# Prompt attention with two heads in row halves, weights scaled before they are turned, values stationary, and z made transposed

## The chip, the cores and the metric

The kernel runs on one core of a Trainium2 chip, in one launch. The metric is the device time of an execution in microseconds (us); the time before is the median of three runs. TensorE multiplies, VectorE, ScalarE and GpSimd (POOL in the rows) work on elements, SyncE issues most of the DMAs.

## The reference

Two layers on a prompt of 512 tokens and 64 sample tokens (8 sequences of 8), width 1024, all in fp32. The first layer is a Conformer convolution mixer, the second native sparse attention with 16 heads of 64 in 4 key/value groups. What matters here is the prompt part of the second layer:

```python
h = x @ w_in                       # q, six kv streams, gates, z
s = einsum("bqgrd,bngd->bqgrn", q, kc) * scale ; o_cmp = softmax(s, mask) @ vc      # compressed keys
# selected blocks: 512 tokens are 8 blocks of 64, all are selected, so this is causal attention
o_sel = softmax(q @ k_sel * scale, causal) @ v_sel
# window of 512: causal attention again
o_win = softmax(q @ k_win * scale, causal) @ v_win
o = g0 * o_cmp + g1 * o_sel + g2 * o_win
y = (o.reshape(B, T, 1024) * silu(z)) @ w_out
```

The gates g0, g1, g2 are sigmoids of the projection, one for each token and head. The sample part attends over 2048 cached tokens in pages and follows later in the program.

## The kernel before, in words

The program is written by hand, engine by engine, with semaphores: each engine runs its list in order, `wait_ge` holds it, `then_inc` signals. SBUF is one tensor, `arena`, carved up by hand with `at(kib, n)`; PSUM is eight banks of 128 x 512. In the trace nearly every operand therefore is called arena or bank, and lines tell operations apart. An fp32 product leaves two records of TensorE, a transpose one.

The order of the program is: convolution layer; compression of the cached keys; projections of the second layer (kv, q, z, gates); the compressed branch of the prompt; the prompt's attention loop; the sample's attention; the output projection.

*Projections.* q is made transposed: the weights are stationary, 128 of their columns at a time, and the tokens move in two halves of 288 (L1688, into `qT`, channel pair m by token). ScalarE evacuates one half, VectorE the other. Pair m of 0 to 7 holds two heads: rows 0 to 63 the head of one group, rows 64 to 127 that of the next. z is made with tokens in the rows (`prompt_product`, L432, and for the sample tokens `sample_product`, L442, which puts even and odd k into the two column halves of the array, sums them on VectorE). ScalarE makes the sigmoid of z and VectorE multiplies it by z, into `zr`. The gates follow (L422). Of z's sample rows eight transposes are made for later (L1719).

*The attention loop.* A unit of `UNITS` is one head, one block i of 128 queries and one branch br (selected or window): n = (i + 1) x 128 keys. There are 128 units, 32 in each of four passes (a hardware loop of two, twice). For a unit TensorE makes the scores over 128 rows (L1782); the stationary operand is `qs`, which GpSimd fills (L787) with one head's rows of `qT` and zeros in the other half. VectorE adds the mask and takes the negated maximum in one custom operation (L1359), ScalarE the exponential with its sum (L1004), TensorE turns the weights (L1796), ScalarE copies them out (L1012), and TensorE multiplies with the turned weights stationary and 64 columns of values moving (L1806). VectorE makes one over the sum (L1346), times the gate (L1353), and adds the product to the token-major output `att` (L1368), which holds the compressed branch's part already.

*Behind the loop* VectorE multiplies `att` by `zr` (L1375), TensorE turns it by `transpose_tile` (L412), and ScalarE and VectorE copy it to `oT` (L401). SyncE waits for these (`oz_ready`, `oT_ps`) and then starts the loads of the sample's next keys (L616).

## Time and profile before

| | |
|---|---|
| median of three runs | 1585.61 us (1584.46 to 1587.10) |
| profiled execution, its own time | 1588.21 us |
| its span, first to last instruction | 1586.6 us |
| mean granted clock of TensorE | 0.958 |
| TensorE busy | 1448.8 us, 91% of the span |
| VectorE, ScalarE, GpSimd busy | 946.5, 354.4, 519.7 us |

Busy shares are means over stages with different limits, so the stage that is changed has to be read by itself. A granted clock of 1.00 is 2.4 GHz, 0.50 is 1.2 GHz. TensorE's records overlap: a stream's pace is read from start to start, not from their lengths.

### The profile page before, as it was taken

Reading aid. Unit: us, or ns where it says so; the run is one execution under the profiler, and the core shown is the slowest. Engines: PE = TensorE matmul, PEld = TensorE weight load, DVE = VectorE, ACT = ScalarE, POOL = GpSimd, SP = SyncE. Lnnn points to the kernel's source line nnn. Section 1 sums busy time; section 2 is a strip of 40 time slices with the busy share of each in tenths; the row PEclk is TensorE's granted clock in tenths of the full one; section 3 lists DMA queues with packets and bytes.
Section 4 is the critical chain, followed back from the end, with each engine's and each line's share of the span. In section 5 each row is a group of like instructions: output and inputs, shape, how many; then the busy total and the mean of one; then the engine's idle time right before and its main releaser. Section 6 shows DMA issues by size and latency. Waiting matters only on the chain.

```text
span 1586.6 us, 23308 instructions
## 1 busy us (share of the span) xinstructions
PE 1448.8 (91%) x7469; PEld 1016.4 (64%) x7469; DVE 946.5 (60%) x1998; ACT 354.4 (22%) x832; POOL 519.7 (33%) x626
## 2 busy tenths in 40 slices
PE   3999999998799979998999999879998979999897
PEld 3777777776544457877644764667787756666642
DVE  0799999999595488786411001256565754555435
ACT  1222211111230011111000001216675633333200
POOL 0366666674562158885000000030000034333100
PEclk9999999999899999999999999689999989999889
DMA  5133331355314145655022632011000056554611
GB/s 156 43 89 89 88 89 45 88 172 217 81 62 159 46 115 169 170 162 179 0 79 53 179 70 55 4 57 56 1 1 1 1 181 200 187 188 158 153 40 47
DMA packets 154668, 156.00 MB, mean 98 GB/s; under 512 B 46630, under 2 KB 131081, under 8 KB 154377
## 3 DMA queue, kind: packets, MB, share of 16 engines
q1 hardware_dynamic: 134470, 99.79, 21.5%
q0 software_dynamic: 16384, 50.35, 10.3%
q10 hardware_dynamic: 3720, 4.73, 0.9%
q8 instruction: 44, 0.72, 0.2%
q14 instruction: 50, 0.41, 0.1%
HBM read 148.02 MB, written 16.38 MB: 104 GB/s over the span
## 4 chain that ended last, share of the span: by engine, by line
PE 59%; DVE 20%; POOL 10%; issue 6%; DMA 2%; ACT 1%; POOLq 0%; SPq 0%; DVEq 0%; ACTq 0%
DVE bank L1101 13%; POOL arena L743 9%; PE bank L432 9%; PE bank L1521 8%; PE bank L1782 5%; PE bank L1806 4%; PE bank L1688 4%; PE bank L1569 4%; PE bank L1921 4%; PE bank L1588 3%; PE bank L1848 3%; PE bank L1892 3%; PE bank L1796 2%; PE bank L1869 2%; DMA arena<-in_x_sample_dram 1%
## 5 line engine op out<-in xcount | busy, mean ns | idle before, releaser
L1521 PE MATMUL bank<-arena 128*128 128x288 f32 x1536 | 381.3, 408 | 8.1 <-DVE arena L1086 8.1
L1521 PEld LDWEIGHTS bank<-arena 128*128 128x128 f32 x1536 | 290.4, 191 | 87.1 <-issue 9.4
L1101 DVE SCALAR_TENSOR_TENSOR bank<-arena,bank 128x512 f32<-128x512 f32 x448 | 296.4, 750 | 0.0
L743 POOL DMA_INDIRECT arena<-in_cache_kv_dram,arena x128 | 156.3, 1221 | 114.5 <-PE bank L1591 44.4
L432 PE MATMUL bank<-arena 128*128 128x512 f32 x320 | 140.0, 595 | 1.2 <-DVE arena L1249 1.1
L432 PEld LDWEIGHTS bank<-arena 128*128 128x128 f32 x320 | 60.0, 190 | 80.3 <-issue 78.9
L693 POOL TENSOR_TENSOR arena<-arena 128x248 f32<-128x248 f32 x128 | 82.1, 680 | 78.9 <-ACT arena L846 78.1
L809 POOL DMA_DIRECT2D arena<-in_cache_kv_dram x128 | 71.7, 560 | 98.5 <-issue 98.5
L1782 PE MATMUL bank<-arena 128*128 128x128 f32 (+3 forms) x256 | 100.1, 479 | 1.6 <-DVE arena L1319 1.6
L757 POOL MEMSET arena<- 128x1024 f32 x1 | 1.0, 952 | 295.3 <-ACT arena L982 295.3
L1174 DVE STREAM_TRANSPOSE arena<-arena 128x1024 f32<-128x1024 f32 x64 | 73.9, 1212 | 37.6 <-DMA arena<-in_cache_kv_dram,arena 37.6
L1806 PE MATMUL bank<-arena 128*128 128x64 f32 x640 | 86.7, 268 | 0.0
L1806 PEld LDWEIGHTS bank<-arena 128*128 128x128 f32 x640 | 82.6, 194 | 2.9 <-issue 0.6
L1892 PE MATMUL bank<-arena 128*128 128x512 f32 x160 | 78.3, 614 | 0.0
L700 POOL TENSOR_TENSOR arena<-arena 128x1024 f32<-128x1024 f32 (+1 forms) x64 | 76.3, 1192 | 5.0
L1004 ACT ACTIVATE arena<-bank,arena 128x128 f32<-128x128 f32 (+3 forms) x128 | 67.5, 528 | 46.2 <-DVE arena L1359 45.9
L1627 PE MATMUL bank<-arena 128*128 128x256 f32 x256 | 61.7, 397 | 10.8 <-DVE arena L1174 10.7
L1569 PE MATMUL bank<-arena 128*128 128x512 f32 x128 | 58.4, 616 | 11.1 <-issue 11.1
L1796 PEld LDWEIGHTS bank<-arena 128*128 128x128 f32 x320 | 41.9, 145 | 39.8 <-issue 21.8
L1796 PE MATMUL bank<-arena 128*128 128x128 f32 x320 | 58.2, 280 | 8.1 <-ACT arena L1004 8.1
L1359 DVE CUSTOM_DVE_ANT_0 bank<-bank,arena 128x128 f32<-128x128 f32 (+3 forms) x128 | 63.6, 501 | 0.8 <-DVE arena L1319 0.8
L1848 PE MATMUL bank<-arena 128*64 128x32 f32 (+2 forms) x1472 | 59.6, 235 | 4.4 <-DMA arena<-in_cache_kv_dram 4.4
(254 smaller groups left out, 2126.1 us busy)
## 6 DMA issues: line engine op xcount, KB each, us to landing
arena<-in_conv_w_in_dram SPq DMA_DIRECT2D x48, 512.0 KB, 5.3
arena<-in_cache_kv_dram SPq DMA_DIRECT2D x128, 128.0 KB, 2.5
arena<-in_cache_kv_dram POOLq DMA_DIRECT2D x128, 128.0 KB, 3.0
arena<-in_nsa_w_in_dram SPq DMA_DIRECT2D x64, 128.0 KB, 2.4
arena<-in_cache_win_dram SPq DMA_DIRECT2D x16, 512.0 KB, 4.3
out_dram<-in_cache_win_dram SPq DMA_DIRECT2D x1, 8064.0 KB
arena<-in_nsa_w_in_dram SPq DMA_DIRECT2D x24, 256.0 KB, 3.8
arena<-in_conv_w_out_dram SPq DMA_DIRECT2D x16, 256.0 KB, 6.2
```

The source lines that it names most:

```text
L432: ins = pe.matmul(bank[t][:, :], lhs(k, t), ring[:, k], start=k == 0, stop=k == KT - 1)
L693: ch.mark(pool.tensor_tensor(terms[:, :, n, 0:TAPS], ups[c][:, :, n:n + TAPS], pars[:, ct:ct + 1, 0:TAPS].broadcast_to([P, NB, TAPS]), ALU ...
L700: ch.link(pool.tensor_tensor(flat[:, :, 0:half], flat[:, :, 0:half], flat[:, :, half:2 * half], ALU.add))
L743: pool.indirect_dma_start(xc[b % 2][:, j, i], None, token_rows, bass.IndirectOffsetOnAxis(row_ids[:, col:col + 1], 0)).then_inc(xc_in[b % ...
L1101: ch.mark(dve.scalar_tensor_tensor(op if k == TAPS - 1 else part, src, w, part, ALU.mult, ALU.add))
L1521: last = pe.matmul(bank[pair + h][:, 0:HALF], w[:, k], xT[:, k, h * HALF:(h + 1) * HALF], start=k == 0, stop=k == KT - 1)
L1569: last = pe.matmul(bank[t][:, :], y[:, c, t * P:(t + 1) * P], ring[:, c % RING], start=c == 0, stop=c == CT - 1)
L1782: pe.matmul(bank[u % 3][:, 0:n], qs[c][:, g2, i * P:(i + 1) * P], ktp[:, br, gp, 0:n], start=True, stop=True).then_inc(u_sc, 1)
L1796: last = pe.transpose(bank[3 + u % 2][:, k * P:(k + 1) * P], prob[:, u % 3, k * P:(k + 1) * P], ident)
L1806: last = pe.matmul(bank[5 + v % 3][:, 0:HD], probT[:, v % 2, k * P:(k + 1) * P], kvr[:, k, col:col + HD], start=k == 0, stop=k == i)
L1848: last = pe.matmul(bank[5 + g // 2][o:o + HD, 0:32].rearrange("p (q r) -> p q r", q=TS), v[:, g * HD:(g + 1) * HD], rhs, start=n == 0 and ...
L1892: last = pe.matmul(s_bank[n][:, :], qb[:, c, g], ktb[n % 2][:, g], start=g == 0, stop=g == 1)
```

## The change

A unit is now a pair of heads (m, i, br), 64 in all, and the loop is written out. The two heads' scores come straight from `qT`, rows 0 to 63 and rows 64 to 127, each into its own bank, so GpSimd fills no `qs`. VectorE makes both maxima and ScalarE both exponentials; VectorE makes one over both sums and the gate product; then GpSimd multiplies each head's weights by its column (a new step). TensorE turns the scaled weights into banks 4 and 5, each of them single; ScalarE copies bank 4 out and VectorE bank 5. The values are the stationary operand, 64 columns a head, in the two column halves of the array, and the turned weights move. All products of a pair m, both branches and all four blocks, add up in one bank, which begins with the compressed branch's output (a product with the identity, L1738 of the new kernel). VectorE multiplies that bank by the transposed z into `oT`, once for each m. z is projected in the form of q, with ScalarE's Silu as its evacuation. What lay behind the loop is gone; SyncE, GpSimd and VectorE go on when `u_fo` has reached 8.

```diff
-UNITS = [(g2, i, br, c) for c in range(2) for g2 in range(2) for i in range(TP // P) for br in range(2)]
+UNITS = [(m, i, br) for m in range(8) for i in range(TP // P) for br in range(2)]
+NU = len(UNITS)
...
+        prob = at(66, 4 * 2 * 512).rearrange("p (c g n) -> p c g n", c=4, g=2)
+        probT = [[at(k, 512) for k in pair] for pair in ((82, 86), (186, 188))]
...
-            sp.wait_ge(oz_ready, 4)
-            sp.wait_ge(oT_ps, 4)
+            sp.wait_ge(u_fo, 8)
...
+            for u in range(NU):
+                n = (UNITS[u][1] + 1) * P
+                k = u % 4 * 2
+                pool.wait_ge(u_gs, u + 1)
+                for g2 in range(2):
+                    if u or g2:
+                        pool.wait_ge(u_sw, 2 * u + g2)
+                    pool.tensor_scalar(prob[:, u % 4, g2, 0:n], prob[:, u % 4, g2, 0:n], ust[:, 24 + k + g2:25 + k + g2], None,
+                                       ALU.mult).then_inc(u_sw, 1)
...
+                for r in range(GRP):
+                    for h in range(2):
+                        if r < GRP - 1 or h == 0:
+                            act.wait_ge(q_ps, it * 7 + (14 + 2 * r + h + 1))
+                        else:
+                            act.wait_ge(ring_used, it * RING + (CT + 6 * RING))
+                        act.activation(zT[:, bass.ds(it * 4 + r, 1), h * HALF:(h + 1) * HALF].rearrange("p m t -> p (m t)"),
+                                       bank[2 * r + h][:, 0:HALF], ACT.Silu).then_inc((q_ev_a, q_ev_v)[h], 1)
...
+            for u in range(NU + 2):
+                if u < NU:
+                    n = (UNITS[u][1] + 1) * P
+                    k = u % 4 * 2
+                    for g2 in range(2):
+                        act.wait_ge(u_mx, 2 * u + g2 + 1)
+                        if u >= 4:
+                            act.wait_ge(u_tp, 2 * (u - 4) + g2 + 1)
+                        act.activation(prob[:, u % 4, g2, 0:n], bank[u % 2 * 2 + g2][:, 0:n], ACT.Exp, scale=-1.0,
+                                       bias=ust[:, k + g2:k + g2 + 1], accum_out=ust[:, 8 + k + g2:9 + k + g2]).then_inc(u_ex, 1)
+                if u >= 2:
+                    v = u - 2
+                    n = (UNITS[v][1] + 1) * P
+                    act.wait_ge(u_tp, 2 * v + 1)
+                    if v >= 2:
+                        act.wait_ge(u_pv, v - 1)
+                    act.copy(probT[v % 2][0][:, 0:n], bank[4][:, 0:n]).then_inc(u_pt[0], 1)
...
+            for u in range(NU + 3):
+                if u < NU:
+                    n = (UNITS[u][1] + 1) * P
+                    k = u % 4 * 2
+                    for g2 in range(2):
+                        dve.wait_ge(u_sc, 2 * u + g2 + 1)
+                        b = bank[u % 2 * 2 + g2][:, 0:n]
+                        dve.tensor_tensor_reduce(b, b, wide[:, TP - n:TP], -1.0, BIG, ALU.add, ALU.min, ust[:, k + g2:k + g2 + 1]
+                                                 ).then_inc(u_mx, 1)
+                if 1 <= u <= NU:
+                    m, i, br = UNITS[u - 1]
+                    k = (u - 1) % 4 * 2
+                    head = m // GRP * 8 + m % GRP
+                    dve.wait_ge(u_ex, 2 * u)
+                    ch.link(dve.reciprocal(ust[:, 16 + k:18 + k], ust[:, 8 + k:10 + k]))
+                    dve.tensor_tensor(ust[:, 24 + k:26 + k], ust[:, 16 + k:18 + k], gates[:, i, head:head + 5:4, 1 + br], ALU.mult
+                                      ).then_inc(u_gs, 1)
+                if 2 <= u < NU + 2:
+                    v = u - 2
+                    n = (UNITS[v][1] + 1) * P
+                    dve.wait_ge(u_tp, 2 * v + 2)
+                    if v >= 2:
+                        dve.wait_ge(u_pv, v - 1)
+                    dve.tensor_copy(probT[v % 2][1][:, 0:n], bank[5][:, 0:n]).then_inc(u_pt[1], 1)
+                if u >= 10 and (u - 2) % 8 == 0:
+                    m = (u - 10) // 8
+                    dve.wait_ge(u_pv, 8 * m + 8)
+                    dve.tensor_tensor(oT[:, m, 0:TP], bank[6 + m % 2][:, :], zT[:, m, 0:TP], ALU.mult).then_inc(u_fo, 1)
...
-            with pe.Fori(0, 2) as it:
+            with pe.Fori(0, 4) as it:
...
-            pe.wait_ge(q_ev_a, 12)
-            pe.wait_ge(q_ev_v, 12)
-            with pe.Fori(0, 2) as it:
-                for k in range(KT):
-                    pe.wait_ge(ring_in[k], it * 32 + 176)
-                    prompt_product(pe, x_tile, k, lambda t: pe.wait_ge(zz_ev, it * 5 + (t + 1)), zz_ps)
-                    if k % PACK == PACK - 1:
-                        sample_product(pe, x_tile, k - PACK + 1, lambda t: pe.wait_ge(zz_ev, it * 5 + (t + 1)))
+            pe.wait_ge(q_ev_a, 20)
+            pe.wait_ge(q_ev_v, 20)
...
+            def scores(u):
+                m, i, br = UNITS[u]
+                n = (i + 1) * P
+                if u >= 2:
+                    pe.wait_ge(u_ex, 2 * u - 2)
+                for g2 in range(2):
+                    h = slice(g2 * HD, (g2 + 1) * HD)
+                    pe.matmul(bank[u % 2 * 2 + g2][:, 0:n], qT[h, m, i * P:(i + 1) * P], ktp[h, br, m // GRP, 0:n],
+                              start=True, stop=True).then_inc(u_sc, 1)
+            def turn(u):
+                i = UNITS[u][1]
+                for g2 in range(2):
+                    pe.wait_ge(u_sw, 2 * u + g2 + 1)
+                    if u:
+                        pe.wait_ge(u_pt[g2], u)
+                    for k in range(i + 1):
+                        last = pe.transpose(bank[4 + g2][:, k * P:(k + 1) * P], prob[:, u % 4, g2, k * P:(k + 1) * P], ident)
+                    last.then_inc(u_tp, 1)
+            def add_values(u):
+                m, i, br = UNITS[u]
+                out = bank[6 + m % 2]
+                if u % 8 == 0:
+                    if m >= 2:
+                        pe.wait_ge(u_fo, m - 1)
+                    for t in range(4):
+                        pe.matmul(out[:, t * P:(t + 1) * P], att[:, t, m].rearrange("p g d -> p (g d)"), ident,
+                                  start=t == 0, stop=False)
+                for g2 in range(2):
+                    pe.wait_ge(u_pt[g2], u + 1)
+                for k in range(i + 1):
+                    for g2 in range(2):
+                        col = (3 + 2 * br) * 256 + (m // GRP * 2 + g2) * HD
+                        last = pe.matmul(out[g2 * HD:(g2 + 1) * HD, i * P:(i + 1) * P], kvr[:, k, col:col + HD],
+                                         probT[u % 2][g2][:, k * P:(k + 1) * P], start=False, stop=br == 1 and i == 3 and k == i)
+                last.then_inc(u_pv, 1)
+            for u in range(NU + 3):
+                if u < NU:
+                    scores(u)
+                if 2 <= u < NU + 2:
+                    turn(u - 2)
+                if u >= 3:
+                    add_values(u - 3)
+            pe.wait_ge(u_fo, 8)
...
```

On TensorE, in the loop, where the block's size grows to 512 keys, stands before (one head; x counts instructions of a row):

```order
L1782 MATMUL bank<-arena 128x512
L1792 REGISTER_ALU
L1796 MATMUL bank<-arena 128x128 x3
L1806 MATMUL bank<-arena 128x64 x2
L1782 MATMUL bank<-arena 128x512
L1792 REGISTER_ALU
L1796 MATMUL bank<-arena 128x128 x3
L1806 MATMUL bank<-arena 128x64 x3
```

and in the changed kernel, at the same sizes:

```order
L1718 MATMUL bank<-arena 128x512 x2
L1728 MATMUL bank<-arena 128x128 x6
L1745 MATMUL bank<-arena 64x128 x4
L1718 MATMUL bank<-arena 128x512 x2
L1728 MATMUL bank<-arena 128x128 x6
L1745 MATMUL bank<-arena 64x128 x6
L1718 MATMUL bank<-arena 128x128 x2
L1728 MATMUL bank<-arena 128x128 x8
L1745 MATMUL bank<-arena 64x128 x6
```

One score product became two, the transposes and the value products of two heads stand together, and the value products have 64 output rows and 128 moving columns. The scores of unit u, the turning of unit u-2 and the values of unit u-3 follow each other (before: u+2, u, u-1).

On VectorE one unit of the loop before, between two masked maxima (L1359, in the listing the row with its accumulator behind it):

```order
L1359 ISA bank,arena<-bank,arena 128x384
L1359 ISA arena 128x1
L1362 REGISTER_ALU
L1367 REGISTER_ALU
L1368 SCALAR_TENSOR_TENSOR arena<-bank,arena 128x64
L1345 REGISTER_ALU
L1346 RECIPROCAL arena<-arena 128x1
L1348 REGISTER_ALU
L1352 REGISTER_ALU
L1353 ISA
L1353 TENSOR_TENSOR arena<-arena 128x1
```

and in the changed kernel one pair of heads:

```order
L1307 ISA bank,arena<-bank,arena 128x512
L1307 ISA arena 128x1
L1307 ISA bank,arena<-bank,arena 128x512
L1307 ISA arena 128x1
L1314 RECIPROCAL arena<-arena 128x2
L1315 TENSOR_TENSOR arena<-arena 128x2
L1323 COPY arena<-bank 128x384
```

The accumulation of 64 columns (L1368) and the register arithmetic are gone, reciprocal and gate product serve two heads, and a copy of a turned bank (L1323) has come in behind them, ahead of the next pair's maxima.

## Rows read from the trace of the kernel before

**Rows 1.** The page: the span and part 1, busy time of the engines.

```profile
span 1586.6 us, 23308 instructions
...
PE 1448.8 (91%) x7469; PEld 1016.4 (64%) x7469; DVE 946.5 (60%) x1998; ACT 354.4 (22%) x832; POOL 519.7 (33%) x626
```

**Rows 2.** Windows: start to end, length, busy of each engine, clock, DMA.

```profile
1070.50:1263.50 193.00, 184.21 (x1216) 149.52 (x1216) 120.43 (x652) 126.07 (x384) 7.43 (x13) 0.96 0.04 12
1165.40:1212.50 47.10, 46.60 (x325) 38.62 (x325) 30.77 (x169) 31.90 (x97) 2.45 (x4) 1.00 0.01 2
...
1263.50:1271.70 8.20, 4.15 (x33) 3.47 (x33) 7.28 (x11) 2.35 (x4) 0.74 (x3) 1.00 0.00 1
1006.30:1021.80 15.50, 15.50 (x72) 14.11 (x72) 0.00 (x0) 0.84 (x4) 0.00 (x0) 0.53 0.00 1
1329.80:1410.80 81.00, 73.64 (x827) 52.65 (x827) 44.28 (x141) 28.10 (x59) 27.76 (x53) 0.98 0.58 192
```

**Rows 3.** Timeline of TensorE in the attention loop: start, length, instruction.

```profile
1139.84 1.08 PE L1782 MATMUL bank<-arena 128*128 128x512 f32 x2
1140.75 0.49 PE L1796 MATMUL bank<-arena 128*128 128x128 f32 x3
...
1141.69 0.44 PE L1782 MATMUL bank<-arena 128*128 128x128 f32 x2
1141.97 0.60 PE L1796 MATMUL bank<-arena 128*128 128x128 f32 x4
1142.41 0.78 PE L1806 MATMUL bank<-arena 128*128 128x64 f32 x6
1143.03 0.33 PE L1782 MATMUL bank<-arena 128*128 128x128 f32 x1
```

**Rows 4.** Chain that ended last, projection stage: start, length, what.

```profile
876.24 62.33 PE bank L1688 x256
...
939.62 13.99 PE bank L432 x32
953.62 1.87 PE bank L442 x8
...
1006.28 15.54 PE bank L422 x72
```

**Rows 5.** Timeline, all engines, one head's chain at 512 columns.

```profile
1150.82 1.08 PE L1782 MATMUL bank<-arena 128*128 128x512 f32 x2
...
1152.13 0.70 DVE L1359 CUSTOM_DVE_ANT_0 bank<-bank,arena 128x512 f32<-128x512 f32 x1
...
1152.75 0.14 DVE L1359 DVE_READ_ACCUMULATOR2_ANT arena<- 128x1 f32 x1
...
1152.92 0.69 ACT L1004 ACTIVATE arena<-bank,arena 128x512 f32<-128x512 f32 x1 [0.18 <-DVE arena L1359]
...
1153.27 0.15 DVE L1346 RECIPROCAL arena<-arena 128x1 f32<-128x1 f32 x1
...
1153.60 0.57 ACT L1012 COPY arena<-bank 128x512 f32<-128x512 f32 x1
1153.65 0.16 DVE L1353 TENSOR_TENSOR arena<-arena 128x1 f32<-128x1 f32 x1 [0.23 <-DVE arena L1346]
```

**Rows 6.** Groups of GpSimd by shape: busy, mean ns | idle before.

```profile
L700 POOL TENSOR_TENSOR arena<-arena 128x512 f32<-128x512 f32 x16 | 20.2, 1261 | 1.3
...
L787 POOL COPY arena<-arena 64x512 f32 x16 | 9.8, 613 | 131.8 <-PE bank L1782 130.9 <-POOL arena L778 0.4
...
L797 POOL COPY arena<-arena 128x256 f32 x4 | 1.6, 402 | 22.9 <-PE bank L1892 22.9
```

**Rows 7.** Timeline behind the attention loop.

```profile
1263.58 4.63 DVE L1375 TENSOR_TENSOR arena<-arena 128x1024 f32<-128x1024 f32 x4
...
1268.95 1.94 PE L412 MATMUL bank<-arena 128*128 128x128 f32 x16 [1.87 <-DVE arena L401]
...
1271.88 0.38 SPq L616 DMA_DIRECT2D arena<-in_cache_kv_dram  x1
```

More of the change, by code:

```diff
@@ L343, in build_program @@
         u_tp = sem("u_tp")
-        u_pt = sem("u_pt")
+        u_gs = sem("u_gs")
+        u_sw = sem("u_sw")
+        u_pt = [sem(f"u_pt{g}") for g in range(2)]
         u_pv = sem("u_pv")
         u_fo = sem("u_fo")
-        qs_ready = sem("qs_ready")
-        oz_ready = sem("oz_ready")
-        oT_ps = sem("oT_ps")
         e_sc = sem("e_sc")
@@ L366, in build_program @@
         e_oz = sem("e_oz")
-        oT_ev = [sem(f"oT_ev{w}") for w in range(2)]
         x1_ev = [sem(f"x1_ev{w}") for w in range(2)]
@@ L977, in _ @@
                 act.copy(ktp[:, n // 2, n % 2], bank[4 + n][:, :]).then_inc(kt_ev_a, 1)
[L978 to L979 removed]
+            act.copy(zts, zT[:, :, TP:TOK]).then_inc(kt_ev_a, 1)
             for st_ in range(2):
@@ L1716, in _ @@
                 last = pe.transpose(bank[0][:, n * 64:(n + 1) * 64], kvr[0:64, 4, col:col + P], ident[0:64, 0:64])
-            last.then_inc(kt_ps, 1)
-            for m in range(8):
-                last = pe.transpose(bank[1][:, m * 64:(m + 1) * 64], zr[0:64, 4, m * P:(m + 1) * P], ident[0:64, 0:64])
             last.then_inc(kt_ps, 1)
```

165 lines of the change are left out of this document (6 added, 159 removed).

## The prediction

> **What bounds the kernel now.** I read the page first [rows 1]: TensorE is busy 91% of a span of 1586.6 us, VectorE 60%. The profiled execution took 1588.2 us, so 1.6 us lie around its span, and it stands 2.6 us above the median of 1585.6; the sum below is made against 1588.2 and then moved by 2.6. Next I cut the span by stage [rows 2]. The change touches three neighbouring pieces. The attention loop over 128 units (one head, one block of 128 queries, one branch) runs from 1070.5 to 1263.5, 193.0 us, with TensorE busy 184.2 of them, VectorE 120.4, ScalarE 126.1 and GpSimd 7.4. Behind it lie 8.2 us in which VectorE multiplies by z and TensorE turns the result. Ahead of it the z projection ends in a small gates projection whose 15.5 us run at a granted clock of 0.53. All lie one behind the other on the chain that ended last, so what a stage loses, the kernel loses.
>
> Then I read in the timeline what TensorE does inside the loop [rows 3], from start to start. A score product of 512 columns takes 0.91 us, one of 128 columns 0.28; four transposes take 0.44 us, 0.11 each; a values product leaves two records, and six records take 0.62 us. One loop pass of 32 units has 8 of each size (k = 1 to 4 tiles): scores 8 x (0.28 + 0.49 + 0.70 + 0.91) = 19.0 (the middle two on the line between the ends), 80 transposes 8.8, 160 value records 16.5, in all 44.3 us. The pass measured 47.1 [rows 2]: 6% is waiting. TensorE's own work sets this loop.
>
> **The change, part by part.** *Scores.* Today each head multiplies over 128 rows of which 64 are zeros. Afterwards two heads lie in the two halves of the rows, into two banks. If the halves run together, one pair costs what one head costs now. I price columns by the projection: 256 records of 288 columns in 62.33 us [rows 4], 0.243 each, which is 0.432 for 512 and 0.108 for 128. A pair over k tiles takes two record times, 0.216 k. With k of 2.5 in the mean and 64 units: 34.6 us; one after the other 69.1. No row of this trace has products in row halves. The nearest is the sample's product in column halves [rows 4]: 8 records of 512 columns take 1.87 us, 0.234 each, where the full array needs 0.437 (13.99 for 32). So halves do overlap, and I take 34.6.
>
> *Values.* They become stationary, 64 columns for each head, and the transposed weights move, 128 columns, two heads in column halves: 160 pairs of two record times, 160 x 0.216 = 34.6 us. Column halves are what the rows show. Today it is 640 x 0.103 = 66 us.
>
> *Transposes and added products.* The 320 transposes stay, 35.2 us. New are 32 products of the compressed branch's output with the identity, 64 records x 0.108 = 6.9 us; they replace the 32 transposes behind the loop.
>
> *Changes of shape.* Each unit now goes from row halves to the full array to column halves: three switches. The projection runs 32 full records in 13.99 us and 8 in halves in 1.87 [rows 4], together 15.86; 36 record times of 0.432 are 15.55; the rest, 0.3 us, holds two switches and a semaphore. I take 0.12 for one: 3 x 64 x 0.12 = 23.0 us.
>
> TensorE's sum is 34.6 + 34.6 + 35.2 + 6.9 + 23.0 = 134.3 us, against 177 (4 x 44.3) now.
>
> *The other engines.* VectorE: two masked maxima of 0.62 us at 512 columns (start to the read of its accumulator, [rows 5]) and 0.22 at 128 by the same slope of a column, 0.42 in the mean; reciprocal to end of the gate product 0.54; a copy out of a turned bank 0.41 (priced as the maximum, the one operation of that size on VectorE that reads a bank). That is 1.8 us a unit, 115 in all, plus 8 products by z. It loses 128 small accumulations. ScalarE: two exponentials (0.68 to its next start at 512, [rows 5]) and one copy, some 90 us. Both stay below TensorE's 134, but VectorE no longer by much, and at k = 1 it is above it: 0.44 + 0.54 + 0.22 = 1.2 us against 0.65 + 0.36 = 1.0.
>
> *GpSimd* gets a new step in the middle: each head's weights times a column before they are turned. The trace has no such operation on it. Copies took 0.402 us at 256 and 0.613 at 512 columns, a two-operand product 1.261 at 512 [rows 6]. One operand is read and one written, so it is nearer to the copy: 0.61 and 0.40, some 0.46 in the mean, 58 us in all. The bound from above is the two-operand row; from below the copy's own time. The Trainium skill (GPSIMD Engine Reference, section 3.1) gives 769 ns for a good one-input loop over 512 elements; by that the stage would be some 5 us longer, an estimate.
>
> *Waiting.* The ring is longer now. For k = 4, from a pair's start [rows 5]: 1.31 to the first maximum, 0.62 to the second, 0.79 to its exponential, 0.8 for that (0.68 and a hand-over), 0.54 for the gate, 1.22 for GpSimd: 5.3 us, and TensorE turns that unit two units later, after 2 x 2.95 us of its own work. That holds. Two places are tight. ScalarE's copy of unit u-2 is queued behind both exponentials of unit u, and the next turn waits for it, since banks 4 and 5 are single: 1.31 + 0.62 + 0.79 + 0.68 + 0.57 = 4.0 us after the start of a pair, where TensorE has 3.9 us of other work (pair, turning, values, pair). And at k = 1 and 2 the fixed parts weigh more than TensorE's 1.0 and 1.66 us. Today's loop waits 6%. Zero would give 134, 25% 168. I take 12%, between today's and the far end because only a few of eight units are tight: 151 us.
>
> *Loop.* The program is written out instead of looped, so the restarts with their half-clock stretches go (they are in today's 193.0, not in my sum). Nothing is added for them.
>
> *Behind the loop* [rows 7]: from 1263.58 VectorE multiplies 4.63 us, TensorE turns until after 1270, and the loads of the next keys start at 1271.88; 8.2 us. Afterwards one product of 512 columns, 0.7 us and a hand-over, 1.0 in all, and the same loads wait for it. Gain 7.2.
>
> *The z projection* takes the form of the query projection, 62.33 us [rows 4]. Today it starts at 939.62, and TensorE goes on with 72 of the 80 gate records at 1006.28, 66.7 us later, since it waits for VectorE's products. Afterwards it waits for one evacuation by ScalarE, 0.7 us, with 0.5 for the hand-over between the loops. The 8 gate records that were done ahead come back at 15.5 / 72 = 0.215 each, 1.7 us. So 66.7 becomes 62.3 + 1.2 + 1.7 = 65.2: gain 1.5. The eight z transposes lay beside VectorE's work: nothing.
>
> Sum: 193.0 - 151 = 42.0, with 7.2 and 1.5 that is 50.7. 1588.2 - 50.7 = 1537.5, and against the median **1535 us**.
>
> **The rivals.** *The row halves don't run together.* Then TensorE has 34.6 us more, 169; VectorE is farther off and waiting shrinks to some 4%, 175 us, 24 more than forecast: 1559. For it: no row shows row halves; against it: column halves overlap. *GpSimd pays the two-operand price*: 0.40 to 1.26 us, 0.83 in the mean, 0.75 more a unit; with half of it exposed 24 us: 1559. *Switches cost more*: if the array has to empty first, a switch waits until the record before it has ended. Two score records of 512 columns last 1.08 us in all, but transposes start 0.91 behind their start, and four transposes last 0.60 where the next work starts at 0.44 [rows 3]; 0.16 to 0.17 is hidden today and would be seen, on top of a start. At 0.25 each 192 switches cost 25 us more: 1560. The Trainium skill (TensorEngine Tiling (Array Packing), Key Properties) says that changing the tiling mode drains TensorE; by it this rival is the rule for every switch, and by the projection's row most of it is not paid. *Better than forecast*: waiting at today's 6% (143), and the gates projection keeping the full clock. Today its 15.5 us at 0.53 follow a pause of TensorE that gets shorter; at the full clock it would take 8. That makes -8 and -8: 1519.
>
> *Slower:* TensorE's clock falls. The clock fell in today's trace after TensorE had paused (the loop has 0.96 in all, its third pass 1.00), and the new loop has more and shorter pauses on three hand-overs. At 1.2 GHz the 134 us become 268. The gain of 50.7 is used up when 38% of TensorE's work (50.7 of 134) runs at that level; if all does, the kernel ends at 1669, and at half of it at 1602. Against it: between 1329.8 and 1410.8 TensorE is busy 73.6 of 81 us, full of short pauses, at 0.98 [rows 2].
>
> **Numbers.** Forecast 0.52 (own range 1526 to 1545); row halves 0.11; GpSimd 0.11; switches 0.05; better 0.16; clock 0.05. The range is 1516 to 1565: it leaves out the clock case, half of the worst mixtures of two rivals and what lies below the better case. About 0.2%, 3 us, is what a measurement can tell from no change. Faster 0.94, same 0.01, slower 0.05.
>
> **What would show it.** The loop's length should be near 151 us with TensorE's clock at 0.95 or more; a pair of scores of 512 columns should take about 0.9 to 1.0 us from the first record to the transposes behind it, and its two heads' records should start together (1.8 us if they don't); value records in twos, 0.11 us per record time; GpSimd's product at 512 columns 0.6 us (1.3 if the rival holds); waits of TensorE on ScalarE's copy and on GpSimd, some 15 us. Behind the loop the key loads should start within 1.5 us of the last values product. The prediction is wrong if VectorE or ScalarE is found busy without a break, or if the stages before 939 or behind the loop change their length.

## The result and the profile after

The changed kernel takes 1579.78 us (median of 7 runs, 1577.33 to 1580.46); beside it the kernel before took 1584.46 (7 runs, 1582.94 to 1587.10). The ratio is 0.9962, with a 95% interval from 0.9949 to 0.9975. Forecast were 1535 us and a range of 1516 to 1565. The sign came as forecast; of the 50 us there are 5, and they don't come from the loop, which was to give 42: it got longer.

The page of the changed kernel, profiled at a span of 1578.1 us (beside [rows 1]):

```profile
span 1578.1 us, 22202 instructions
...
PE 1417.9 (90%) x7589; PEld 979.8 (62%) x7589; DVE 919.8 (58%) x1780; ACT 318.0 (20%) x769; POOL 645.9 (41%) x734
```

TensorE, VectorE and ScalarE have less to do by 31, 27 and 36 us. GpSimd has 126 us more. Windows over the z projection, the gates projection, the attention loop and what is behind it, and the waits inside the loop (windows as in [rows 2]; waits: who waits, for whom, us, times, longest):

```profile
876.12:1001.16 125.04, 124.40 (x512) 97.20 (x513) 3.66 (x8) 9.95 (x25) 0.00 (x0) 1.00 0.38 94
1001.10:1016.50 15.40, 15.07 (x80) 13.80 (x80) 0.00 (x0) 2.31 (x6) 0.00 (x0) 0.63 0.01 3
1064.60:1263.20 198.60, 159.18 (x1280) 95.16 (x1280) 109.40 (x456) 92.51 (x320) 138.91 (x128) 0.98 0.04 12
...
1263.20:1264.80 1.60, 0.29 (x2) 0.32 (x3) 0.75 (x3) 0.00 (x0) 0.79 (x3) 1.00 0.00 0
```

```profile
ACT arena L987 <- DVE arena L1307: 102.6, 63, 5.2
PEld bank L1728 <- POOL arena L775: 72.1, 91, 1.3
POOL arena L775 <- DVE arena L1315: 50.0, 41, 5.6
DVE bank L1307 <- PE bank L1718: 49.4, 55, 2.6
PE bank L1728 <- POOL arena L775: 37.4, 67, 1.0
```

The loop takes 198.6 us, where it took 193.0 and 151 were forecast. Among TensorE's own waits one stands out: its transposes (L1728) stand idle 37.4 us, 67 times, for GpSimd's product (L775). That product by shape, a group for each row (busy us, mean ns | idle before it), to be set against [rows 6]:

```profile
L775 POOL TENSOR_SCALAR arena<-arena 128x512 f32<-128x512 f32 x32 | 50.1, 1565 | 5.2 <-DVE arena L1315 2.4 <-POOL arena L775 1.3
L775 POOL TENSOR_SCALAR arena<-arena 128x384 f32<-128x384 f32 x32 | 39.8, 1245 | 12.0 <-DVE arena L1315 9.1 <-POOL arena L775 1.3
L775 POOL TENSOR_SCALAR arena<-arena 128x256 f32<-128x256 f32 x32 | 29.6, 925 | 19.0 <-DVE arena L1315 17.5
L775 POOL TENSOR_SCALAR arena<-arena 128x128 f32<-128x128 f32 x32 | 19.4, 606 | 23.6 <-DVE arena L1315 21.0 <-POOL arena L775 1.2
```

1565 ns at 512 columns, where the forecast had 610 and its dearer rival 1261; 138.9 us in all against 58. And one place of the timeline (start, length, instruction):

```profile
1102.89 1.13 PE L1718 MATMUL bank<-arena 64*128 64x512 f32 x4
...
1106.90 0.70 DVE L1307 CUSTOM_DVE_ANT_0 bank<-bank,arena 128x512 f32<-128x512 f32 x1 [0.76 <-PE bank L1718]
...
1108.37 0.16 DVE L1315 TENSOR_TENSOR arena<-arena 128x2 f32<-128x2 f32 x1
...
1108.62 3.22 POOL L775 TENSOR_SCALAR arena<-arena 128x512 f32<-128x512 f32 x2 [0.28 <-DVE arena L1315]
...
1110.24 0.66 PE L1728 MATMUL bank<-arena 128*128 128x128 f32 x4
...
1111.90 0.66 PE L1728 MATMUL bank<-arena 128*128 128x128 f32 x4 [1.00 <-POOL arena L775]
1112.01 1.56 POOL L775 TENSOR_SCALAR arena<-arena 128x512 f32<-128x512 f32 x1 [0.17 <-POOL arena L775]
```

The scores of a unit start at 1102.89. VectorE makes its factors behind the maxima of the next unit (the first of these at 1106.90); they are ready at 1108.53. GpSimd needs 3.22 us for both heads; TensorE turns head 0 at 1110.24 and head 1 at 1111.90, with a whole us of nothing between. The next product starts 0.17 us after the one before it ended, held by GpSimd's wait for itself. But note the sum: GpSimd is busy 138.9 of 198.6 us and itself waits 50. It is not full, which left open whether its price or its place was at fault.

The pieces: the loop starts 5.9 us earlier (1064.6 against 1070.5), is 5.6 longer, and the stage behind it is 6.8 shorter (the key loads start at 1264.80, 1.6 us behind the loop's window; before 8.4, [rows 7]). The rest of the 8.5 us between the two spans, 1.4, lies further on.

### The profile page after: what moved, and what is told of

Same layout as the page of the kernel before. It is cut to its first block, busy times and chain, and to the rows that moved or that the text cites. A ratio compares the mean times of both kernels' runs of the same rounds, so it can differ in the third digit from the quotient of the medians.

```text
span 1578.1 us, 22202 instructions
## 1 busy us (share of the span) xinstructions
PE 1417.9 (90%) x7589; PEld 979.8 (62%) x7589; DVE 919.8 (58%) x1780; ACT 318.0 (20%) x769; POOL 645.9 (41%) x734
## 4 chain that ended last, share of the span: by engine, by line
PE 51%; DVE 22%; POOL 16%; issue 6%; DMA 2%; ACT 1%; POOLq 0%; SPq 0%; DVEq 0%; ACTq 0%
DVE bank L1082 13%; POOL arena L735 9%; PE bank L1471 8%; PE bank L1638 8%; POOL arena L775 6%; PE bank L425 5%; PE bank L1519 4%; PE bank L1862 4%; PE bank L1538 3%; PE bank L1789 3%; PE bank L1833 3%; PE bank L1810 2%; DVE bank L1307 1%; PE bank L1718 1%; DMA arena<-in_x_sample_dram 1%
## 5 line engine op out<-in xcount | busy, mean ns | idle before, releaser
L1471 PE MATMUL bank<-arena 128*128 128x288 f32 x1536 | 381.8, 408 | 8.1 <-DVE arena L1067 8.1
L1471 PEld LDWEIGHTS bank<-arena 128*128 128x128 f32 x1536 | 290.7, 191 | 87.2 <-issue 9.4
L775 POOL TENSOR_SCALAR arena<-arena 128x128 f32<-128x128 f32 (+3 forms) x128 | 138.9, 1085 | 59.7 <-DVE arena L1315 50.0
L1638 PE MATMUL bank<-arena 128*128 128x288 f32 x512 | 124.4, 406 | 1.1 <-DVE arena L1222 1.1
L1638 PEld LDWEIGHTS bank<-arena 128*128 128x128 f32 x512 | 97.2, 190 | 28.0 <-issue 1.2
L1728 PE MATMUL bank<-arena 128*128 128x128 f32 x320 | 60.8, 296 | 37.8 <-POOL arena L775 37.4
L1307 DVE CUSTOM_DVE_ANT_0 bank<-bank,arena 128x128 f32<-128x128 f32 (+3 forms) x128 | 60.7, 516 | 49.5 <-PE bank L1718 49.4
L425 PE MATMUL bank<-arena 128*128 128x512 f32 x192 | 84.0, 595 | 0.1
L1728 PEld LDWEIGHTS bank<-arena 128*128 128x128 f32 x320 | 33.9, 141 | 80.4 <-POOL arena L775 72.1
L1833 PE MATMUL bank<-arena 128*128 128x512 f32 x160 | 78.4, 615 | 0.0
L1519 PE MATMUL bank<-arena 128*128 128x512 f32 x128 | 58.7, 618 | 11.1 <-issue 11.1
L425 PEld LDWEIGHTS bank<-arena 128*128 128x128 f32 x192 | 36.0, 190 | 47.6 <-issue 47.1
```

The costliest lines, as they stand in the source:

```text
L425: ins = pe.matmul(bank[t][:, :], lhs(k, t), ring[:, k], start=k == 0, stop=k == KT - 1)
L775: pool.tensor_scalar(prob[:, u % 4, g2, 0:n], prob[:, u % 4, g2, 0:n], ust[:, 24 + k + g2:25 + k + g2], None, ALU.mult).then_inc(u_sw, 1)
L1307: dve.tensor_tensor_reduce(b, b, wide[:, TP - n:TP], -1.0, BIG, ALU.add, ALU.min, ust[:, k + g2:k + g2 + 1]).then_inc(u_mx, 1)
L1471: last = pe.matmul(bank[pair + h][:, 0:HALF], w[:, k], xT[:, k, h * HALF:(h + 1) * HALF], start=k == 0, stop=k == KT - 1)
L1519: last = pe.matmul(bank[t][:, :], y[:, c, t * P:(t + 1) * P], ring[:, c % RING], start=c == 0, stop=c == CT - 1)
L1638: last = pe.matmul(bank[2 * r + h][:, 0:HALF], ring[:, k, r * P:(r + 1) * P], xT[:, k, h * HALF:(h + 1) * HALF], start=k == 0, stop=k == K ...
```

## The experiments

Loop is the window from the first score to the end of the last values product. Each median stands with its ratio to the kernel before that ran on the same chip; the medians of the kernel before lay between 1583.2 and 1586.8 us, so small differences between rows are read by the loop or the ratio. "No scaling" or "nobody" means that the kernel leaves the scaling out.

| run | who scales, and how | loop, us | kernel, us | ratio, 95% |
|---|---|---|---|---|
| changed kernel | GpSimd | 198.6 | 1579.8 | 0.9962 [0.9949, 0.9975] |
| e_copy | GpSimd, a copy (no scaling) | 159.5 | 1541.1 | 0.9707 [0.9690, 0.9723] |
| e_noscale | nobody (no scaling) | 159.3 | 1540.3 | 0.9715 [0.9691, 0.9739] |
| e_split | VectorE, GpSimd | 163.2 | 1547.8 | 0.9753 [0.9728, 0.9778] |
| e_bcast | GpSimd, broadcast form | 169.5 | 1552.8 | 0.9801 [0.9786, 0.9816] |
| e_bsplit | VectorE, GpSimd broadcast | 176.8 | 1557.8 | 0.9837 [0.9822, 0.9853] |
| e_vector | VectorE | 162.1 | 1544.7 | 0.9757 [0.9739, 0.9776] |
| e_vact | ScalarE, VectorE | 168.9 | 1552.1 | 0.9785 [0.9763, 0.9807] |
| e_skew | GpSimd, one unit later | 171.5 | 1552.4 | 0.9778 [0.9746, 0.9810] |
| e_nowait | GpSimd, no wait for itself | 191.0 | 1572.6 | 0.9913 [0.9882, 0.9944] |
| e_sknowait | GpSimd, both | 162.7 | 1545.1 | 0.9747 [0.9719, 0.9775] |
| e_vskew | VectorE, one unit later | 163.4 | 1545.3 | 0.9734 [0.9707, 0.9762] |
| e_onehalf | nobody, scores unpaired | 193.4 | 1575.0 | 0.9950 [0.9932, 0.9968] |

**Is it GpSimd's step?** Three kernels take it away or halve it.

```
e_copy      pool.tensor_copy(prob[...], prob[...])            # for tensor_scalar
e_noscale   -  the step;  turn(): pe.wait_ge(u_gs, u + 1)     # for u_sw
e_split     head 0: dve.tensor_scalar(...) behind the gate product; head 1: GpSimd
```

> GpSimd copies the 512 columns onto themselves in place of scaling them (the scaling is left out); all waits stay. Theory A (the loop is held by the price of GpSimd's instruction): if the copy takes 0.61 us at 512 columns as the prediction had it, GpSimd is busy about 60 us in the loop, the loop takes 150 to 165 us instead of 198 and the kernel 1532 to 1548. Theory B (the ring of waits or TensorE's own work holds the loop near 190 and GpSimd only fills it): the loop stays at 185 or more, the kernel at 1568 or more. Theory C (contention with VectorE): the copy takes 1.2 us or more at 512 too and little changes.

> GpSimd does nothing in the loop and the transposes wait for the factors themselves (the scaling is left out). This measures what TensorE and the rest of the ring need. Theory A: the loop takes 145 to 157 us (the predicted TensorE sum of 134 and some 10% of waits), the kernel 1528 to 1540. Theory B: 185 or more, the kernel 1568 or more.

> Head 0 of each pair is scaled by VectorE, head 1 by GpSimd; nothing is left out. Theory A: GpSimd has 64 products of 1.085 us on average, 69 us; VectorE gets 64 of about 0.38, 24 us, and comes to 130; neither is the bound, so the loop takes 155 to 168 us and the kernel 1538 to 1552, faster than both kernels. Theory B: the loop stays above 185 and the kernel above 1568. Theory C: GpSimd's product gets slower or faster with what VectorE does, away from 1.565 at 512 columns by over 10%.

With a copy in the same place, and every wait kept, GpSimd's busy time in the loop is 58.3 us (the forecast's 58) and the loop 159.5:

```profile
1064.90:1224.40 159.50, 147.43 (x1280) 95.95 (x1280) 108.27 (x455) 92.52 (x320) 58.30 (x128) 0.98 0.05 15
```

```profile
1063.40:1222.70 159.30, 147.29 (x1280) 95.86 (x1280) 107.89 (x456) 92.37 (x320) 0.00 (x0) 0.98 0.05 15
```

The second row is the loop without the step. The two kernels are the same within their intervals, so a step of the forecast's price is free, and theory B (the ring holds the loop near 190) is dead. Split over two engines, with nothing left out, the kernel takes 1547.8: faster than the kernel before and than the changed one. The loop of e_noscale lies just above theory A's interval (159.3 against 145 to 157); the array's changes of shape below answer for that. Theory C has a point too: GpSimd's product at 512 columns rose by 11% in e_split, to 1744 ns.

**What does the instruction cost by itself?** Operations of 128x512 in a stretch where GpSimd is idle.

> Single operations of 128x512 are timed on GpSimd in the stretch of the z projection, where GpSimd has nothing else to do; the loop itself is that of the changed kernel. The scaling in the loop of the changed kernel took 1.565 us at 512 columns, where the prediction had 0.61. Theory A (this is the instruction's own price): the product with a column of factors takes 1.5 to 1.6 us here too, alone, and as long beside twelve products and eight two-operand operations of VectorE; the plain copy takes about 0.6 to 0.9. Theory C (it is slow because VectorE works in the same memory): alone it takes at most 1.0 us, beside VectorE 1.5 or more. Also timed: a factor given as a constant, a product written elsewhere, a two-operand product, a product with a broadcast column, 64 partitions instead of 128, and the same product on VectorE (expected 0.45 us by the row of 520 columns) and on ScalarE (expected 0.6 to 0.7 by the row of the exponential). Whole time that of the changed kernel, 1580, within 0.2%.

Groups of GpSimd in that kernel (L752 product with a column of factors, L753 with a constant, L754 written elsewhere, L755 copy, L756 two operands, L757 column broadcast as second operand, L758 64 partitions; L761 the product beside VectorE):

```profile
L761 POOL TENSOR_SCALAR arena<-arena 128x512 f32<-128x512 f32 x9 | 14.7, 1632 | 15.5 <-DVE arena L1249 14.8
L752 POOL TENSOR_SCALAR arena<-arena 128x512 f32<-128x512 f32 x2 | 3.1, 1571 | 0.2
L754 POOL TENSOR_SCALAR arena<-arena 128x512 f32<-128x512 f32 x2 | 3.1, 1562 | 0.2
L758 POOL TENSOR_SCALAR arena<-arena 64x512 f32<-64x512 f32 x2 | 3.1, 1557 | 0.2
L753 POOL TENSOR_SCALAR arena<-arena 128x512 f32<-128x512 f32 x2 | 3.0, 1489 | 0.2
L756 POOL TENSOR_TENSOR arena<-arena 128x512 f32<-128x512 f32 x2 | 2.5, 1270 | 0.2
L757 POOL TENSOR_TENSOR arena<-arena 128x512 f32<-128x512 f32 x2 | 2.1, 1041 | 0.2
L755 POOL COPY arena<-arena 128x512 f32<-128x512 f32 x2 | 1.2, 610 | 0.1
```

1571 ns with nothing beside it: the price is the instruction's own, and theory C (VectorE makes it slow) falls; beside VectorE's work the same product takes 1632. The form that reads one tensor is dearer than the one that reads two, and writing the same product as a two-operand one with a broadcast column saves a third. The measurement decides against the 769 ns that the forecast quotes. ScalarE's product took 0.72 us at 512 columns. The kernel took 1577.7 us in its one run, so the operations at the side cost nothing.

**Price or place?** The cheaper form, alone and split, and VectorE for both heads:

```
e_bcast    pool.tensor_tensor(p, p, ust[...].broadcast_to([P, n]), ALU.mult)
e_bsplit   the same for head 1, dve.tensor_scalar for head 0
e_vector   dve.tensor_scalar for both, behind the gate product
```

> GpSimd's product is written as a two-operand product with the column of factors broadcast, nothing else changes and nothing is left out. That form took 1.041 us at 512 columns beside idle engines, against 1.571 for the form in the changed kernel. With a fixed part of 0.3 us it would be 0.76 on average, 97 us for 128 and some 110 with the steps between them, well under the 159 us that the loop took without any scaling. Theory A (the instruction's own price holds the loop): loop 160 to 168 us, kernel 1541 to 1550, over 30 us faster than the changed kernel. Rival D (GpSimd's place in the ring matters more than its sum: the two products of a unit stand one after the other before the second head's transposes): the loop stays at 170 or more, the kernel at 1552 or more.

> Head 0 scaled by VectorE, head 1 by GpSimd in the broadcast form. Nothing is left out. Theory A: GpSimd about 49 us, VectorE 130; the loop is then held by TensorE alone, 160 to 163 us, the kernel 1541 to 1547, as the kernel without scaling within 0.3%. Rival D: the two products now run side by side, so this beats the broadcast form on GpSimd alone by 8 us or more. Theory A alone gives a difference of at most 4 us.

> VectorE scales both heads in the form with a column of factors, GpSimd does nothing in the loop. Nothing is left out. VectorE's product took 0.488 us at 512 columns in the loop with head 0 on VectorE; 128 of about 0.37 on average are 47 us, so VectorE comes to 108 + 47 = 155 us of a loop that needs 159 without it. If sums alone count the loop takes 162 to 168 us and the kernel 1543 to 1550. If VectorE's order (each product stands ahead of the next unit's mask step and of the copy of the transposes) costs waits, 172 to 185 us and 1553 to 1566.

The loop of e_bcast, 169.5, lies between the two theories, its kernel, 1552.8, where rival D had it: GpSimd's sum was 92.1 us of 169.5, and still 10 us were lost against no scaling. e_bsplit went the wrong way. It has the smallest load on GpSimd, 46.0 us, and is 10 us slower than e_split, which loads it with 79.8. VectorE's sum in the loop is what rose, from 129.1 to 161.8 of 176.8 us. The timeline of e_bsplit tells why:

```profile
1149.49 1.37 DVE L1319 TENSOR_SCALAR arena<-arena 128x512 f32<-128x512 f32 x1
1149.53 1.04 POOL L775 TENSOR_TENSOR arena<-arena 128x512 f32<-128x512 f32 x1 [1.56 <-DVE arena L1315]
```

Both are released by the same factor; GpSimd takes its usual 1.04 us, VectorE 1.37 instead of 0.49. Over the loop VectorE's products of 512 columns had a mean of 1365 ns here; in e_split, beside the slower form of GpSimd, 488, and there it was GpSimd's that grew, from 1565 to 1744. In e_vector, with no GpSimd beside it, 484. The Trainium skill (SBUF — State Buffer, Who interferes with whom) describes a pair of ports that VectorE's two-port modes and GpSimd share, of which whoever issues first holds the whole instruction long. e_bsplit agrees in that VectorE ends only after GpSimd has (1150.86 against 1150.57), but not in the order: VectorE's record starts first (1149.49 against 1149.53). e_split doesn't agree in that there neither side waited out the other's instruction. Why GpSimd's two forms differ in this is open.

e_vector has no such neighbour. VectorE comes to 145.2 us of 162.1 and the kernel to 1544.7, 35 us less than the changed kernel.

> Pairs of operations of 128x512 on VectorE and GpSimd side by side in the stretch of the z projection; the loop is that of the changed kernel. VectorE's product with a column of factors took 0.488 us beside no two-operand product of GpSimd and 1.365 in the loop with GpSimd's broadcast product. Theory C2 (the two exclude each other while VectorE runs its fast form and GpSimd a two-operand product): VectorE's product takes 1.0 us or more beside GpSimd's broadcast product and 0.48 before GpSimd starts. Beside GpSimd's plain copy it is expected between 0.5 and 0.8. VectorE's two-operand product beside GpSimd's: no difference from 0.69 if only the fast form is hindered. Whole time 1580 within 0.3%.

Groups of VectorE in that kernel: L1257 is its product alone, L1260 the same beside GpSimd's broadcast products (GpSimd from 942.0 to 951.6 us), L1263 beside its copies (951.7 to 963.7; the first of the eight still met the last broadcast product), L1266 a two-operand product beside the rest of these copies and the first of GpSimd's two-operand products.

```profile
L1260 DVE TENSOR_SCALAR arena<-arena 128x512 f32<-128x512 f32 x8 | 8.5, 1062 | 0.4 <-DVE arena L1257 0.2
L1266 DVE TENSOR_TENSOR arena<-arena 128x512 f32<-128x512 f32 x8 | 8.4, 1048 | 0.4
L1263 DVE TENSOR_SCALAR arena<-arena 128x512 f32<-128x512 f32 x8 | 6.0, 753 | 0.4
L1257 DVE TENSOR_SCALAR arena<-arena 128x512 f32<-128x512 f32 x4 | 1.9, 486 | 0.1
```

486 ns alone, 1062 beside the broadcast product, 753 beside the copy: theory C2 holds. Its last part does not. VectorE's two-operand product took 1048 mostly beside GpSimd's copies, where the same form takes 692 in the mask stage of this kernel, so not only the product with a column is hindered. What two two-operand products do to each other was hardly measured, since VectorE ran ahead. The kernel took 1579.8 us in its one run.

**Slack.** One more unit between scores and transposes, one wait less on GpSimd, then both:

```
e_skew       turn(u - 2), add_values(u - 3)  ->  turn(u - 3), add_values(u - 4)
e_nowait     then_inc((u_sw, u_sv)[g2], 1);  -  pool.wait_ge(u_sw, 2 * u + g2)
e_sknowait   both;   e_vskew: e_vector with turn(u - 3)
```

> The changed kernel with its slow product on GpSimd, but the transposes and all behind them come one unit later (three units behind the scores instead of two). Nothing is left out and no instruction is added. In the changed kernel GpSimd was busy 138.9 of 198.6 us, so its sum alone does not fill the loop. Rival D (what counts is the time from the scores to the transposes, and GpSimd's two products lie in it): with one more unit of slack GpSimd can work through the long and the short units evenly; the loop falls to its sum and the steps between its products, 160 to 172 us, and the kernel to 1541 to 1555. Theory A in its plain form (the loop goes at GpSimd's pace whatever the order): the loop stays at 188 or more and the kernel at 1568 or more.

> The changed kernel with a semaphore for each head, so that GpSimd doesn't wait for its own last product before the next one. Nothing is left out. By the records 0.10 to 0.17 us lie between two products. If that wait costs what it shows, the loop loses about 0.1 us for each of the products that are exposed, 6 to 16 us of 198, kernel 1564 to 1574. If the gap is the engine's own (it goes from one instruction to the next no faster), nothing changes, within 0.3% of 1580.

> The changed kernel with its slow product on GpSimd for both heads, with one more unit between scores and transposes and without GpSimd's wait for its own last product. Nothing is left out. If the remaining 12 us of the loop (171 against 159) are GpSimd's own sum with its steps (138.9 and 32 of waits, 13 of them between its products), the loop falls to 160 to 166 and the kernel to 1541 to 1547, and the slow instruction costs next to nothing. If they are the ring's, loop 169 to 171 and kernel 1550 to 1553.

> VectorE scales both heads and the transposes come one unit later. Nothing is left out. VectorE's sum is 155 us, TensorE's busy time 147 of a loop of 162. If the remaining waits are the ring's, one more unit of slack takes most of them: loop 152 to 158 us, kernel 1535 to 1541, the fastest. If VectorE is then the bound with its steps between instructions, the loop stays at 160 to 163 and the kernel at 1543 to 1546.

```profile
1063.80:1235.30 171.50, 150.65 (x1280) 95.52 (x1280) 110.02 (x456) 92.62 (x320) 138.87 (x128) 0.98 0.04 14
```

```profile
1064.70:1227.40 162.70, 149.03 (x1280) 95.68 (x1280) 108.30 (x455) 92.49 (x320) 136.19 (x128) 0.98 0.05 15
```

The first row is e_skew, the second e_sknowait. GpSimd does the same 139 and 136 us of the same slow instruction as in the changed kernel, and the loop is 27 and 36 us shorter. So it was the place: rival D holds, and theory A in its plain form falls. In e_sknowait the timeline has eight products of GpSimd without a gap, of 384 and 512 columns though the row names the first only, and TensorE's transposes run beside them:

```profile
1135.13 11.06 POOL L774 TENSOR_SCALAR arena<-arena 128x384 f32<-128x384 f32 x8 [0.65 <-DVE arena L1315]
```

e_nowait alone is worth 7.6 us of loop, the last step of e_sknowait 8.8. Skewing VectorE's version gains nothing (163.4 against 162.1, the second case of the expectation). TensorE still stands idle 14 us in e_sknowait and 15 in e_vskew, about as in e_noscale (12), so what is left is not cured by slack.

ScalarE as the second engine was the last question of the balance:

```
e_vact   act.activation(v0, v0, ACT.Copy, scale=ust[...])   # head 0, behind both exponentials
```

> ScalarE scales head 0, VectorE head 1. Nothing is left out. ScalarE has 92 us and gets 64 products of 0.39 (128 columns) to 0.72 us (512), about 36, so 128 in all; VectorE 108 + 24 = 132. Both lie below TensorE's 147 and there is no GpSimd beside them. If sums count: loop 159 to 162, kernel 1540 to 1544, as fast as VectorE alone (1544.7) or up to 4 faster. If ScalarE's order costs (the product stands ahead of the next copy of the transposes, which then waits for VectorE's factors): loop 166 to 176, kernel 1548 to 1558.

The sums lie as forecast (ScalarE 121.2, VectorE 129.1 us), the loop takes 168.9, the second case: TensorE's loads wait 46.0 us for ScalarE's product and its transposes 18.8 for ScalarE's copy. Load alone again says nothing.

**TensorE's own sum.** Two heads forced onto the same rows, and a probe of the array's changes.

```
e_onehalf   h = slice(0, HD)   # in scores(), for slice(g2 * HD, (g2 + 1) * HD)
e_switch    before scores(16): 24 whole products, 12 pairs in row halves, 1 whole,
            12 pairs in column halves, 1 whole, then alternating, all of 128 columns
```

> As the kernel without scaling, but the scores of both heads are taken from rows 0 to 63 (head 1's scores are replaced by head 0's), so that the two products can't run side by side. The same instructions, columns and row counts. If the row halves did pair before, each pair costs one more product: 0.85 us at 512 columns and 0.53 on average, 34 us over 64 pairs; with TensorE at 147 of 159 us nearly all of it shows: loop 185 to 196, kernel 1565 to 1578. If they did not pair, loop 159 to 161 and kernel 1540.

> The kernel in which VectorE scales, with a probe on TensorE ahead of the scores of unit 16, at the full clock: products of 128 columns with the whole array, with row halves in pairs and with column halves in pairs, twelve of each kind in a row and then alternating. The prediction took 0.108 us for a record time and 0.12 for each change between the kinds. Theory E (the 8 us by which the loop without scaling, 159, exceeds the forecast of 151 are dearer changes): a change costs 0.14 to 0.20 us. Rival F (the changes cost 0.12 and the 8 us are waits of the ring): 0.10 to 0.13. By the starts of the groups in the loop without scaling: a group of n transposes takes 0.11 n + 0.13, a group of n value records 0.055 n + 0.15, two scores of 128 columns at least 0.42 where the columns need 0.22. The probe lengthens the kernel by some 35 us.

In e_onehalf a pair of 512 columns goes from 1.06 us to 1.91 until the transposes start, one product of 512 columns (0.85) more: row halves do run side by side. The loop rose by 34.1 us as expected, but not for that reason alone: TensorE's busy time rose by 44 us. Its idle time fell from 12.0 to 1.7 us, and the half clock at the loop's start went on longer and cost about as much. Window 1075 to 1090 of e_onehalf and of e_noscale:

```profile
1075.00:1090.00 15.00, 15.00 (x46) 7.19 (x46) 5.90 (x21) 5.13 (x15) 0.00 (x0) 0.50 0.01 2
```

```profile
1075.00:1090.00 15.00, 14.26 (x135) 9.75 (x136) 10.58 (x46) 8.86 (x30) 0.00 (x0) 1.00 0.01 2
```

The probe of e_switch (timeline of TensorE; L1707 whole array, L1712 row halves, L1716 column halves; two records for each product):

```profile
1101.18 5.62 PE L1707 MATMUL bank<-arena 128*128 128x128 f32 x48
1106.73 2.95 PE L1712 MATMUL bank<-arena 64*128 64x128 f32 x48
1109.61 0.49 PE L1707 MATMUL bank<-arena 128*128 128x128 f32 x2
1110.03 2.84 PE L1716 MATMUL bank<-arena 128*64 128x128 f32 x48
1112.80 0.49 PE L1707 MATMUL bank<-arena 128*128 128x128 f32 x2
1113.22 0.49 PE L1712 MATMUL bank<-arena 64*128 64x128 f32 x4
1113.64 0.49 PE L1707 MATMUL bank<-arena 128*128 128x128 f32 x2
...
1123.30 0.44 PE L1716 MATMUL bank<-arena 128*64 128x128 f32 x4
1123.67 0.49 PE L1707 MATMUL bank<-arena 128*128 128x128 f32 x2
```

From start to start: 12 pairs in row halves and the change behind them take 2.88 us, one pair with its change 0.42. So a pair costs 2.46 / 11 = 0.224, what one whole product costs ((5.55 - 0.42) / 23 = 0.223), and a change 0.20. Column halves: 2.77 for 12, 0.37 for one, so 0.218 and 0.15. Whole to halves: 0.42 - 0.22 = 0.20. In the loop without scaling (e_noscale: L1708 scores, L1718 transposes, L1735 values, L1305 factors) stand:

```profile
1134.12 1.13 PE L1708 MATMUL bank<-arena 64*128 64x512 f32 x4
...
1135.18 0.87 PE L1718 MATMUL bank<-arena 128*128 128x128 f32 x6
...
1135.98 0.66 PE L1735 MATMUL bank<-arena 128*64 128x128 f32 x8
...
1139.19 0.16 DVE L1305 TENSOR_TENSOR arena<-arena 128x2 f32<-128x2 f32 x1
...
1139.61 0.49 PE L1708 MATMUL bank<-arena 64*128 64x128 f32 x4
```

The group of six transposes took 0.80 from its start to the next, 0.15 more than 6 x 0.109. A unit has three changes, 0.20 behind the scores, 0.15 behind the transposes (behind a whole product the probe has 0.20), 0.15 behind the values: 0.50, 32 us over 64 units, where the forecast had 23.0. Theory E holds, rival F falls. (This kernel took 1586.9 us in its one run, 42 more than e_vector, where some 35 were expected.)

## Why the prediction was wrong

It named the gain that was to be had, and e_noscale and e_vector show it; a step that it priced as free took nearly all of it back. The sign was luck: the loop got 5.6 us longer, and the 5 us of gain come from the stages ahead of it and behind it. By its own steps:

- **GpSimd's product** is the step that failed: "one operand is read and one written, so it is nearer to the copy", 0.46 us in the mean, 58 us. It measured 1.085 and 138.9. At 512 columns its 1565 ns lie above even the bound that was to hold from above (1261, the two-operand row of [rows 6]), so the rival of 1559 did not cover it either. The number of operands was no guide. The Trainium skill's best case of 769 ns for 512 elements (GPSIMD Engine Reference, section 3.1), quoted in the forecast, is half of the 1565 ns that the trace shows.
- **Waiting.** A second step of the forecast was wrong, though alone it would have cost nothing. For k = 4 it has a unit's factors ready 4.1 us after the pair's start (5.3 - 1.22). But VectorE makes them only behind the next unit's maxima: 5.6 us in the changed kernel (1102.89 to 1108.53) and 5.2 even without scaling (1134.12 to 1139.35, e_noscale). TensorE is through with its other work 5.9 us after the pair's start, as forecast (1134.12 to 1139.61 in the same lines, and 0.42 for the short pair of scores that starts there). Two copies still fit in, as e_copy shows; the two slow products don't. They end at 1111.84, 9.0 us after the start. The delay is handed on: the next unit's scores stand behind the late transposes, and its maxima wait for them (49.4 us in the loop). With the broadcast form two products would end 5.2 + 2.1 = 7.3 us after the start, and e_bcast lost 10 us. One more unit of slack takes 27 of the 39 us back; with GpSimd's wait for itself gone as well it is 36. The other tight place, ScalarE's copy, cost 9.5 us in the loop without scaling, which was in the 12%. GpSimd's wait for its own last product, 0.10 to 0.17 us each, was not in the forecast; on the path it costs 8 us.
- **Switches**: 0.12 each assumed, 0.15 to 0.20 measured, 9 us in all, where the rival had 25. With it the sum is 143. The 159.3 us of e_noscale lie 16 above that, and the forecast's 12% were 17. Of the 16, TensorE's idle time is 12.0; the rest is busy time above the sum, some of it in the loop's first 12 us, at a granted clock of 0.72. The dearer switches alone make the forecast 1544. That e_vector and e_sknowait came out at 1544.7 and 1545.1 is luck in part: their loops took 3 us more than the 159, and the stages ahead of the loop gained some 4 more than forecast.
- **Scores in row halves** run together (34.6 us for the pairs: right). **Values** by twos in 0.109 us: right. **Clock**: 0.98 in the loop, no fall. (The changed kernel's VectorE and ScalarE sums, 109.4 and 92.5 us, lie near the forecast's 115 and 90.)
- **Behind the loop**: gain 6.8, forecast 7.2; the loads start 1.6 us behind the loop, where 1.5 was the most.
- **z projection**: forecast 1.5; the next stage starts 5.7 us earlier (1016.53 against 1022.19). The hand-over of 1.1 us ahead of the z products went, since query and z products are one loop now; the hand-over to the gates took 0.6 instead of 1.2; and 80 gate records took 15.1 us where 17.2 were put in, at a granted clock of 0.63 instead of 0.53.

By pieces: 198.6 - 151 = 47.6 us more in the loop, of which 39.3 are GpSimd's step in its place (198.6 - 159.3) and 8.3 the dearer changes; 0.4 more behind it; 4.2 and 1.4 less ahead and further on. That is 42.4, from 1537.5 to the 1579.8 of the profiled execution. The 2.6 us by which the profiled execution of before stood above its median did not recur. What is shown is that the price alone would not have done it (e_sknowait) nor the place alone (e_copy); it took both.

## What to carry to other kernels

When an operation that an engine has not run in the trace enters a ring, price it by the same instruction or not at all: the copy and the two-operand product bounded nothing here, and the range has to reach to where the ring breaks. Put the price into the ring's slack, not into the engine's sum: here an engine busy 70% of the time cost 39 us, and the same work with one more unit of slack and one wait less cost 3. VectorE and GpSimd on neighbouring steps slowed each other here (VectorE's 488 ns became 1365, or GpSimd's 1565 became 1744), and neither split beat VectorE alone; try the step on VectorE alone before splitting it.

## What was not expected of the hardware

- GpSimd's product with one factor for each partition costs 0.29 us and 2.50 ns for each column (606, 925, 1245, 1565 ns), the same for 64 partitions (1557) and nearly for a constant (1489); a copy 610, a two-operand product 1270, with a broadcast column 1041, all at 512 columns.
- VectorE's product with a column of factors, 0.49 us alone at 512 columns, took 1.37 beside GpSimd's broadcast product (e_bsplit) and 0.80 beside a row of GpSimd's slow ones (e_prices), but 0.49 beside a single one (e_split).
- A change between whole array, row halves and column halves costs 0.15 to 0.20 us for fp32 products of 128 columns (e_switch): 0.15 out of column halves, 0.20 into them or between row halves and the whole array.
- TensorE busy for 15.00 of 15 us (e_onehalf) stayed at the 1.2 GHz level in the window from 1075 to 1090 us; with short pauses (e_noscale, busy 14.26 of 15) it was at 2.4 GHz there. Why is open.
